# First attention of a fused two-block kernel: slot exponentials, square root, spreads and slot transposes at other places of a pair

## The chip, the cores and the metric

The kernel runs on one core of one Trainium2 chip. The metric is the device time in microseconds (us) of one execution of the whole program. Engines: TensorE (PE; PEld is its weight load) does matrix products and transposes into PSUM, VectorE (DVE) and ScalarE (ACT) read PSUM and on-chip memory, GpSimd (POOL) reads on-chip memory only, SyncE (SP) starts most DMAs. The engines run beside each other, each in the order of its own program, and wait for each other by semaphores.

## The reference, cut to what matters

The whole reference is two transformer blocks. The change touches the first attention of the first block: four heads of differential attention, and an attention with a compressed, a selected and a window branch, with eight query heads and two key heads. With 512 tokens the selected branch takes all blocks, so it is causal attention.

```
# differential: two softmaxes per head, subtracted, then root-mean-square norm
p = softmax(where(mask, q @ k.T, -inf));  pd = p[:, :, 0] - lam * p[:, :, 1]
o = rms_norm(pd @ v, subln_g) * (1.0 - lam_init)
# sparse: three branches, summed with gates
valid_c = cmp_end[None, :] <= tq[:, None]
pc  = softmax(where(valid_c, q @ kc.T, NEG)) * valid_c     # kc: 31 compressed keys
o_c = pc @ vc
o_s = softmax(causal(q @ ks.T)) @ vs;  o_w = softmax(window(q @ kw.T)) @ vw
out = g0 * o_c + g1 * o_s + g2 * o_w
```

## The kernel before

The attention is a loop of 12 steps (N_EVEN), here called pairs, since each works on two score matrices (e = 0, 1). Pairs 0 to 3 are the four differential heads (N_DIFF = 4): e are the two softmaxes. Pairs 4 to 11 are four slots of the sparse attention, each a pair with the selected keys and one with the window keys (`slot_of`: pair n has slot i = (n - 4) // 2 and kind (n - 4) % 2); e are the two key heads. Both pairs of a slot sum into one PSUM bank, OB0 or OB1 by turns (`even_bank`), and the compressed branch of the slot is added there in the second pair.

The 512 queries are four tiles t of 128, and tile t needs 128 (t + 1) keys. Each engine's order is written out by hand in a function, and every engine works on two pairs at once:

- TensorE (`even_tensor`): `scores(n + 1, t)` for the next pair, `turn(n, k)` (transposes of the scaled probabilities into bank TR0 or TR1 by turns), and `attended(n - 1)` (the product with the values) for the pair before. A turn waits until the copy of the turn two before has freed its bank. `spread(i)` is a product that spreads the reciprocal roots of a head over all rows, `square_sums(n)` sums squares.
- VectorE (`even_vector`): `least(n + 1, t)` copies the scores out of PSUM with the mask and keeps the minimum (L1045), `invert` inverts the sums (L1068, L1070), `copy(n, k)` copies turned probabilities out of TR (L1090; L1085 for a slot's compressed ones), `means` (L1095), `normed(i)` (L1100) multiplies a head by the spread roots, `mixed_low(i)` (L1106) makes the low part of a slot's result.
- ScalarE (`even_scalar`): `exp(n + 1, t)` (L984), `scale(n)` (L991) of tile 3, staging copies (L974), `use(n - 1)` (L999, L1002 or L1004), which waits until `attended(n - 1)` is done, `normed_high` (L1008), and the square root of all heads' means (L1023), once.
- GpSimd (`even_gpsimd`): scales tiles 0 to 2 and makes low parts.

At places between these steps each engine does work of the compressed branch, from a dictionary with keys (pair, place). For slot i (i = 0 to 3): VectorE `masked` and `least_cmp(i)` (mask, minimum, L3208 and L3209), ScalarE `cmp_exp(i)` (L2840, 128 x 248 values), VectorE `scaled_cmp(i)` (sum, inverse, gate, scaling, L3219 to L3224), TensorE turn "cmp" (L872, four transposes), VectorE's copy (L1085), and in `attended` of the slot's second pair the product with the compressed values (L910). VectorE does `least_cmp(i)` at the end of pair 4 + i and `scaled_cmp(i)` in the middle of pair 5 + i. These two places are the same in both kernels.

`even_turns(n)` lists the turns of a pair, with the slot's turn at its place; `comes(n)` is 1 where it stands inside the pair. FIRST_CMP sets from which pair on. Before, the slot's turn 0 is the last of pair 5, and turns 1 to 3 are the third turn of pairs 7 to 9.

Of the kernel before, what the change touches and what calls it, by code (L numbers as in the profile page):

```python
# [127 lines left out]
def build(nc, A, out, debug=None):  # L128
# [84 lines left out]
    with ctx:  # L213
# [577 lines left out]
        TURNS_DIFF = [(t, (0,)) for t in range(TT)]  # L791
        KST = Wl[:, 0:2, :].rearrange("p a (b n) -> p (a b) n", b=2)

        FIRST_CMP = 5

        def even_turns(n):
            if n < N_DIFF:
                return TURNS_DIFF
            if n == FIRST_CMP:
                return TURNS + [("cmp", 0)]  # L800
            return TURNS[:2] + [("cmp", n - FIRST_CMP - 1)] * comes(n) + TURNS[2:]

        def comes(n):
            return 1 if FIRST_CMP + 1 < n < FIRST_CMP + 5 else 0

        def turns_until(n):
            return sum(len(even_turns(m)) for m in range(n))
# [36 lines left out]
        def even_tensor(pe, between):  # L844
# [44 lines left out]
            def attended(n):  # L889
                if n < 0:  # L890
                    return
                pe.wait_ge(even_copied, turns_until(n + 1))
                ps = even_bank(n)
                if n < N_DIFF:
                    if n:
                        pe.wait_ge(even_means, n)
                    for b in range(TT):
                        mm = nc.tensor.matmul(ps[:, b * P:S], lhsT=V[:, b, n * P:(n + 1) * P], rhs=PTE[n % 2][:, 0, b, b * P:S],
                                              start=(b == 0), stop=(b == 3))
                else:  # L900
                    i, kind = slot_of(n)
                    if kind == 0:
                        if i == 0:
                            pe.wait_ge(even_means, N_DIFF)
                        else:
                            pe.wait_ge(even_normed, i)
                        if i >= 2:
                            pe.wait_ge(even_mix_lo, i - 1)
                    else:
                        nc.tensor.matmul(ps[:, :], lhsT=vcc[:, :], rhs=wide[0:HD, 28 + i, :], start=False, stop=False)  # L910
                    for b in range(TT):
                        for e in range(2):
                            c = 512 + kind * P + e * HD
                            mm = nc.tensor.matmul(ps[e * HD:(e + 1) * HD, b * P:S], lhsT=V[:, b, c:c + HD], rhs=PTE[n % 2][:, e, b, b * P:S],
                                                  start=(kind == 0 and b == 0), stop=(kind == 1 and b == 3))
                mm.then_inc(even_out, 1)
# [24 lines left out]
                scores(0, t)  # L941
            then(-1, 3)
            for n in range(N_EVEN):
                scores(n + 1, 0)
                scores(n + 1, 1)
                turn(n, 0)
                turn(n, 1)
                c = comes(n)
                attended(n - 1)
                then(n, 0)  # L950
                if c:
                    turn(n, 2)
                then(n, 1)
                scores(n + 1, 2)
                turn(n, 2 + c)
                if n >= N_DIFF:
                    turn(n, 3 + c)
# [4 lines left out]
                then(n, 3)  # L962
                if 1 <= n <= N_DIFF:
                    square_sums(n - 1)
                if n >= 5 and n % 2:
                    spread((n - 5) // 2)
            attended(N_EVEN - 1)

        def even_high(act, items):
# [6 lines left out]
        def even_scalar(act, between):  # L976
# [35 lines left out]
            for n in range(N_EVEN):  # L1012
# [5 lines left out]
                use(n - 1)  # L1018
                if (n, 0) in between:
                    between[n, 0]()  # L1020
                if n == 5:
                    act.wait_ge(even_inverse, 1)
                    nc.scalar.activation(rmsq[:, 1, :], rmsq[:, 0, :], ACT.Sqrt).then_inc(even_roots, 1)  # L1023
                exp(n + 1, 2)
                exp(n + 1, 3)
                if (n, 1) in between:
                    between[n, 1]()
                if n >= 7 and n % 2:
                    normed_high((n - 7) // 2)
            for n in range(2):  # L1030
# [4 lines left out]
        def even_vector(dve, between):  # L1035
# [75 lines left out]
            combine(0, 0)  # L1111
            combine(0, 1)
            for n in range(N_EVEN):
                if 2 <= n < 2 + N_DIFF:
                    means(n - 2)
                if n == 5:
                    dve.wait_ge(even_means, N_DIFF)
                    nc.vector.reciprocal(rmsq[:, 0, :], rmsq[:, 0, :]).then_inc(even_inverse, 1)
                least(n + 1, 0)
                if (n, 0) in between:  # L1120
                    between[n, 0]()
# [2 lines left out]
                if n < N_DIFF:  # L1124
                    combine(n, 2)
                    combine(n, 3)
                copy(n, 0)
                copy(n, 1)
                if n >= N_DIFF - 1:
                    invert(n + 1, 0)  # L1130
                if (n, 1) in between:
                    between[n, 1]()
                c = comes(n)
                if c:
                    copy(n, 2)
                least(n + 1, 2)
                copy(n, 2 + c)
                if n >= N_DIFF:
# [9 lines left out]
                if n >= N_DIFF:  # L1148
                    for k in range(4 + c, len(even_turns(n))):
                        copy(n, k)  # L1150
                if n >= 6 and n % 2 == 0:
                    mixed_low((n - 6) // 2)
                    normed((n - 6) // 2)
                if (n, 2) in between:
                    between[n, 2]()
            normed(3)
# [1528 lines left out]
        def _(act):  # L2685
# [151 lines left out]
            def cmp_exp(i):  # L2837
# [1 line left out]
                pcv = PC.rearrange("p i t g n -> p (i t g) n")[:, 8 * i:8 * i + 8, 0:N_CMP]  # L2839
                nc.scalar.activation(pcv, pcv, ACT.Exp, scale=-1.0).then_inc(s_smalla, 1)  # L2840

            even_scalar(act, {(1, 0): cmp_hidden_out, (1, 1): cmp_bias, (2, 0): cmp_tanh, (5, 0): lambda: cmp_exp(0), (6, 0): lambda: cmp_exp(1),
                             (7, 0): lambda: cmp_exp(2), (8, 0): lambda: cmp_exp(3)})
            out_splits("out0", 2)
            norm_to_products("out0", "x1", "mlp0", True)
            relu("mlp0")
# [536 lines left out]
```

## Time and profile before

| what | value |
|---|---|
| median of 3 executions | 1940.48 us (1939.13 to 1941.56) |
| profiled execution | 1938.45 us, span 1936.8 us |
| TensorE busy | 1869.3 us, 97% of the span |
| VectorE busy | 1182.5 us, 61% |
| ScalarE busy | 770.1 us, 40% |
| GpSimd busy | 584.4 us, 30% |
| mean granted TensorE clock | 0.991 |
| first attention | about 131 to 270 us |

The profile is of one execution. Its span is the time from the first to the last instruction, the execution's own time is 1.65 us longer. A granted clock of 1.0 is TensorE's full rate. Shares of busy time are means over many stages; what an edit in one stage is worth is seen in the waits of that stage. In the timeline a row's number in brackets is the time for which the engine stood idle ahead of it, with what ended that.

### The profile page before, as it was taken

How to read it: one execution, taken by the hardware profiler on the slowest of the kernel's cores; microseconds unless marked ns; L12 is line 12 of the kernel's file. 1: busy time of each engine (PE TensorE's matmuls, PEld its weight loads, DVE VectorE, ACT ScalarE, POOL GpSimd, SP SyncE). 2: the span in 40 equal slices, each digit the busy share in tenths (PEclk: the TensorE clock that was granted, in tenths of full speed). 3: DMA queues.
4: the chain of work that ended last, by engine and by line, in shares of the span. 5: the costliest groups of instructions: out<-in, count | busy, mean ns of one | idle time of the engine just before them, and what ended most of it. 6: DMA issues, size and time to landing. Idle time of an engine off the chain costs nothing.

```text
span 1936.8 us, 25430 instructions
## 1 busy us (share of the span) xinstructions
PE 1869.3 (97%) x9592; PEld 1523.7 (79%) x9592; DVE 1182.5 (61%) x2008; ACT 770.1 (40%) x1312; POOL 584.4 (30%) x442
## 2 busy tenths in 40 slices
PE   9999799999999999998999999998999999999997
PEld 7876568888888888766888888887887778888876
DVE  4568767752573542275785267454559788776766
ACT  4247543431332232384343133326445354343442
POOL 1234433100000010183210001015346257776740
PEclk9999899999999999999999999999999999999999
DMA  7321033643353123202264245411211233333344
GB/s 280 112 92 45 1 131 109 207 163 109 133 182 119 66 109 109 88 2 87 87 212 159 107 140 179 164 65 66 87 44 66 87 109 109 109 110 129 109 152 152
DMA packets 39391, 222.28 MB, mean 115 GB/s; under 512 B 5936, under 2 KB 6256, under 8 KB 18928
## 3 DMA queue, kind: packets, MB, share of 16 engines
q1 hardware_dynamic: 27616, 178.94, 25.9%
q0 software_dynamic: 11664, 41.80, 6.5%
q8 instruction: 76, 1.25, 0.3%
q14 instruction: 35, 0.29, 0.0%
HBM read 216.59 MB, written 2.10 MB: 113 GB/s over the span
## 4 chain that ended last, share of the span: by engine, by line
PE 76%; DVE 15%; ACT 3%; DMA 2%; issue 2%; POOL 2%; SPq 0%; POOLq 0%; ACTq 0%; DVEq 0%
PE G L416 36%; PE G L2581 7%; PE G L2469 6%; PE TR L2581 5%; PE OB L2581 4%; PE TR L416 2%; PE OB L416 2%; PE G L1652 2%; PE G L2490 2%; DMA KS_sb<-ada 1%; POOL weights_low L442 1%; PE TR L2469 1%; DVE stat_sb L3079 1%; PE OB L2469 1%; PE OB L1652 1%
## 5 line engine op out<-in xcount | busy, mean ns | idle before, releaser
L442 DVE TENSOR_TENSOR weights_low<-ring_sb,weights_high 128x1024 fp32r<-128x1024 f32 x206 | 255.6, 1245 | 379.3 <-ACT weights_high L436 379.3
L436 ACT ACTIVATE weights_high<-ring_sb 128x1024 fp32r<-128x1024 f32 (+1 forms) x312 | 322.1, 1037 | 409.3 <-PE OB L2581 131.4
L416 PE MATMUL G<-xt_high,weights_high 128*128 128x512 f32 (+2 forms) x1256 | 460.6, 367 | 5.6 <-DVE xt_low L1316 2.1
L416 PE MATMUL G<-xt_low,weights_high 128*128 128x512 f32 (+2 forms) x1256 | 457.9, 365 | 0.0
L416 PE MATMUL G<-xt_high,weights_low 128*128 128x512 f32 (+2 forms) x1256 | 457.8, 365 | 0.0
L442 POOL TENSOR_TENSOR weights_low<-ring_sb,weights_high 128x1024 fp32r<-128x1024 f32 (+1 forms) x106 | 262.3, 2486 | 331.1 <-ACT weights_high L436 331.0
L416 PEld LDWEIGHTS G<-xt_high,weights_high 128*128 128x128 f32 (+1 forms) x1256 | 233.7, 186 | 48.6 <-issue 6.8
L416 PEld LDWEIGHTS G<-xt_high,weights_low 128*128 128x128 f32 (+1 forms) x1256 | 233.7, 186 | 38.5
L416 PEld LDWEIGHTS G<-xt_low,weights_high 128*128 128x128 f32 (+1 forms) x1256 | 233.8, 186 | 38.0
L2359 POOL DMA_DIRECT2D KS_sb<-ada x64 | 33.8, 528 | 471.2 <-DVE og_sb L2937 471.2
L2198 DVE SCALAR_TENSOR_TENSOR KS_sb<-G,cols_sb,KS_sb 128x441 f32<-128x441 f32 (+2 forms) x160 | 110.5, 691 | 65.1 <-ACT KS_sb L1917 65.1
L2763 ACT ACTIVATE table_sb<-G 128x512 f32<-128x512 f32 x64 | 38.4, 599 | 199.0 <-PE G L416 199.0
L2198 DVE SCALAR_TENSOR_TENSOR wide_sb<-G,cols_sb,wide_sb 128x441 f32<-128x441 f32 (+2 forms) x160 | 110.4, 690 | 4.0 <-ACT wide_sb L1917 4.0
L2937 DVE SCALAR_TENSOR_TENSOR og_sb<-KS_sb,csil_sb,og_sb 128x512 f32<-128x512 f32 x112 | 84.0, 750 | 20.7 <-DMA KS_sb<-ada 15.7
L3007 DVE TENSOR_TENSOR table_sb<-table_sb 128x512 f32<-128x512 f32 x64 | 44.2, 691 | 74.0 <-ACT hidden_high L2765 74.0
L2581 PE MATMUL G<-weights_high,hidden_high 128*128 128x512 f32 x192 | 74.7, 389 | 0.0
L2581 PE MATMUL G<-weights_low,hidden_high 128*128 128x512 f32 x192 | 74.7, 389 | 0.0
L2581 PE MATMUL G<-weights_high,hidden_low 128*128 128x512 f32 x192 | 74.7, 389 | 0.0
L2469 PE MATMUL G<-weights_high,xt_high 128*128 128x512 f32 (+1 forms) x192 | 72.0, 375 | 2.4 <-DVE weights_low L442 1.5
L2469 PE MATMUL G<-weights_low,xt_high 128*128 128x512 f32 (+1 forms) x192 | 71.6, 373 | 0.0
L2469 PE MATMUL G<-weights_high,xt_low 128*128 128x512 f32 (+1 forms) x192 | 71.5, 373 | 0.0
L984 ACT ACTIVATE SC_sb<-SC_sb,mnp_sb 128x128 f32<-128x128 f32 (+3 forms) x72 | 40.0, 556 | 40.1 <-DVE mnp_sb L1045 39.8
(556 smaller groups left out, 3568.4 us busy)
## 6 DMA issues: line engine op xcount, KB each, us to landing
ring_sb<-chunks SPq DMA_DIRECT2D x155, 1024.0 KB, 4.9
KS_sb<-ada POOLq DMA_DIRECT2D x64, 512.0 KB, 4.2
wide_sb<-x_features SPq DMA_DIRECT2D x4, 512.0 KB, 8.8
X_sb<-slabs SPq DMA_DIRECT2D x1, 2048.0 KB, 14.3
ring_sb<-slabs SPq DMA_DIRECT2D x1, 2048.0 KB, 7.9
rows_sb<-ln_gain POOLq DMA_DIRECT2D x4, 512.0 KB, 5.2
rows_sb<-ln_bias POOLq DMA_DIRECT2D x4, 512.0 KB, 6.0
X_sb<-x SPq DMA_DIRECT2D x4, 512.0 KB, 8.8
```

The source lines that it names most:

```text
L416: mm = nc.tensor.matmul(out, lhsT=a, rhs=b, start=(3 * i + j == 0), stop=(3 * i + j == n - 1))
L436: nc.scalar.activation(Wh[:, n % 4, c], raw_quarter(Q)[:, c], ACT.Copy).then_inc(w_hi, 1)
L442: tt_(out=Wl[:, n % 4, c], in0=raw_quarter(Q)[:, c], in1=Wh[:, n % 4, c], op=ALU.subtract).then_inc(w_lo, 1)
L984: nc.scalar.activation(p, p, ACT.Exp, scale=-1.0, bias=mnp[:, n % 2, t, e:e + 1], accum_out=smp[:, n % 2, t, e:e + 1]).then_inc(even_exp, 1)
L1652: m = mm_(FED[t][half][:, :], lhsT=hidden_lhs(h, kind, k, t), rhs=w[:, s, c], start=(k == 0 and x == 0), stop=(k == 21 and x == 2))
L2198: stt(out=y, in0=ps, scalar=cols2[:, f:f + 1], in1=y, op0=ALU.mult, op1=ALU.add).then_inc(conv_steps, 1)
L2469: mm = nc.tensor.matmul(banks[t][:, 0:width], lhsT=a[:, T_], rhs=b[:, k, 0:width], start=(p == 0 and k == 0 and x == 0), stop=(p == 3 and ...
L2490: mm = nc.tensor.matmul(banks[t][:, :], lhsT=a[:, T_], rhs=b[:, k, :], start=(not more and p == 0 and k == 0 and x == 0), stop=(p == 3 and ...
L2581: mm = nc.tensor.matmul(BANKS[1 - first][t][:, :], lhsT=lh[:, n, T_], rhs=wx[:, k, :], start=(n == 0 and x == 0), stop=(n == 15 and x == 2))
L2763: nc.scalar.activation(act_buf[m % 2], G[m][:, :], ACT.Relu).then_inc(act_out, 1)
L2937: nc.vector.scalar_tensor_tensor(out=ogf, in0=w, scalar=c, in1=ogf, op0=ALU.mult, op1=ALU.add).then_inc(ada_steps, 1)
L3007: nc.vector.tensor_tensor(out=r, in0=r, in1=r, op=ALU.mult).then_inc(hid_steps, 1)
```

## The change

Arithmetic and the number of instructions stay as they are (7789 rows of TensorE and 1715 of VectorE in both). Places change:

- ScalarE: `cmp_exp(i)` moves from the first place of pair 5 + i (behind `scale` and `use`) to the second place of pair 4 + i (behind the last `exp`).
- ScalarE: the square root moves from the middle of pair 5 to its end, behind `cmp_exp(1)`.
- TensorE: the slot's turn i becomes the first turn of pair 6 + i, between `scores(n + 1, 0)` and `scores(n + 1, 1)`, and VectorE's copy of it the first copy of the pair. `attended(n - 1)` keeps its place behind two of the pair's own turns.
- TensorE: `spread(i)` moves from the end of pair 5 + 2i to the middle of pair 6 + 2i, behind `scores(n + 1, 2)`; spread(3) stays at the end of pair 11.
- VectorE: `means` and the reciprocal move to the end of the pair before, and `normed` goes ahead of `mixed_low`.

The diff, whole:

```diff
--- before.py
+++ after.py
@@ -791,17 +791,15 @@
         TURNS_DIFF = [(t, (0,)) for t in range(TT)]
         KST = Wl[:, 0:2, :].rearrange("p a (b n) -> p (a b) n", b=2)
 
-        FIRST_CMP = 5
+        FIRST_CMP = 6
 
         def even_turns(n):
             if n < N_DIFF:
                 return TURNS_DIFF
-            if n == FIRST_CMP:
-                return TURNS + [("cmp", 0)]
-            return TURNS[:2] + [("cmp", n - FIRST_CMP - 1)] * comes(n) + TURNS[2:]
+            return [("cmp", n - FIRST_CMP)] * comes(n) + TURNS
 
         def comes(n):
-            return 1 if FIRST_CMP + 1 < n < FIRST_CMP + 5 else 0
+            return 1 if FIRST_CMP <= n < FIRST_CMP + 4 else 0
 
         def turns_until(n):
             return sum(len(even_turns(m)) for m in range(n))
@@ -889,7 +887,7 @@
             def attended(n):
                 if n < 0:
                     return
-                pe.wait_ge(even_copied, turns_until(n + 1))
+                pe.wait_ge(even_copied, turns_until(n + 1) + (1 if n + 1 == FIRST_CMP else 0))
                 ps = even_bank(n)
                 if n < N_DIFF:
                     if n:
@@ -941,17 +939,19 @@
                 scores(0, t)
             then(-1, 3)
             for n in range(N_EVEN):
+                c = comes(n)
                 scores(n + 1, 0)
+                if c:
+                    turn(n, 0)
                 scores(n + 1, 1)
-                turn(n, 0)
-                turn(n, 1)
-                c = comes(n)
+                turn(n, c)
+                turn(n, 1 + c)
                 attended(n - 1)
                 then(n, 0)
-                if c:
-                    turn(n, 2)
                 then(n, 1)
                 scores(n + 1, 2)
+                if n >= 6 and n % 2 == 0:
+                    spread((n - 6) // 2)
                 turn(n, 2 + c)
                 if n >= N_DIFF:
                     turn(n, 3 + c)
@@ -962,8 +962,8 @@
                 then(n, 3)
                 if 1 <= n <= N_DIFF:
                     square_sums(n - 1)
-                if n >= 5 and n % 2:
-                    spread((n - 5) // 2)
+                if n == N_EVEN - 1:
+                    spread(3)
             attended(N_EVEN - 1)
 
         def even_high(act, items):
@@ -1018,13 +1018,13 @@
                 use(n - 1)
                 if (n, 0) in between:
                     between[n, 0]()
-                if n == 5:
-                    act.wait_ge(even_inverse, 1)
-                    nc.scalar.activation(rmsq[:, 1, :], rmsq[:, 0, :], ACT.Sqrt).then_inc(even_roots, 1)
                 exp(n + 1, 2)
                 exp(n + 1, 3)
                 if (n, 1) in between:
                     between[n, 1]()
+                if n == 5:
+                    act.wait_ge(even_inverse, 1)
+                    nc.scalar.activation(rmsq[:, 1, :], rmsq[:, 0, :], ACT.Sqrt).then_inc(even_roots, 1)
                 if n >= 7 and n % 2:
                     normed_high((n - 7) // 2)
             for n in range(2):
@@ -1111,11 +1111,7 @@
             combine(0, 0)
             combine(0, 1)
             for n in range(N_EVEN):
-                if 2 <= n < 2 + N_DIFF:
-                    means(n - 2)
-                if n == 5:
-                    dve.wait_ge(even_means, N_DIFF)
-                    nc.vector.reciprocal(rmsq[:, 0, :], rmsq[:, 0, :]).then_inc(even_inverse, 1)
+                c = comes(n)
                 least(n + 1, 0)
                 if (n, 0) in between:
                     between[n, 0]()
@@ -1124,15 +1120,12 @@
                 if n < N_DIFF:
                     combine(n, 2)
                     combine(n, 3)
-                copy(n, 0)
-                copy(n, 1)
+                for k in range(2 + c):
+                    copy(n, k)
                 if n >= N_DIFF - 1:
                     invert(n + 1, 0)
                 if (n, 1) in between:
                     between[n, 1]()
-                c = comes(n)
-                if c:
-                    copy(n, 2)
                 least(n + 1, 2)
                 copy(n, 2 + c)
                 if n >= N_DIFF:
@@ -1149,8 +1142,13 @@
                     for k in range(4 + c, len(even_turns(n))):
                         copy(n, k)
                 if n >= 6 and n % 2 == 0:
+                    normed((n - 6) // 2)
                     mixed_low((n - 6) // 2)
-                    normed((n - 6) // 2)
+                if 1 <= n <= N_DIFF:
+                    means(n - 1)
+                if n == N_DIFF:
+                    dve.wait_ge(even_means, N_DIFF)
+                    nc.vector.reciprocal(rmsq[:, 0, :], rmsq[:, 0, :]).then_inc(even_inverse, 1)
                 if (n, 2) in between:
                     between[n, 2]()
             normed(3)
@@ -2839,8 +2837,8 @@
                 pcv = PC.rearrange("p i t g n -> p (i t g) n")[:, 8 * i:8 * i + 8, 0:N_CMP]
                 nc.scalar.activation(pcv, pcv, ACT.Exp, scale=-1.0).then_inc(s_smalla, 1)
 
-            even_scalar(act, {(1, 0): cmp_hidden_out, (1, 1): cmp_bias, (2, 0): cmp_tanh, (5, 0): lambda: cmp_exp(0), (6, 0): lambda: cmp_exp(1),
-                             (7, 0): lambda: cmp_exp(2), (8, 0): lambda: cmp_exp(3)})
+            even_scalar(act, {(1, 0): cmp_hidden_out, (1, 1): cmp_bias, (2, 0): cmp_tanh, (4, 1): lambda: cmp_exp(0), (5, 1): lambda: cmp_exp(1),
+                             (6, 1): lambda: cmp_exp(2), (7, 1): lambda: cmp_exp(3)})
             out_splits("out0", 2)
             norm_to_products("out0", "x1", "mlp0", True)
             relu("mlp0")
```

On ScalarE, around the exponential of slot 0 (L2840, L2838 in the changed kernel) and the square root. L984 are the exponentials of the pairs' scores, L991 scales tile 3, rmsq_sb holds the mean squares. Before:

```order
L984 ACTIVATE SC_sb,smp_sb<-SC_sb,mnp_sb 128x512
L984 ACTIVATE ring_sb,smp_sb<-ring_sb,mnp_sb 128x512
L984 ACTIVATE SC_sb,smp_sb<-SC_sb,mnp_sb 128x128 x2
L984 ACTIVATE SC_sb,smp_sb<-SC_sb,mnp_sb 128x256 x2
L991 ACTIVATE SC_sb<-SC_sb,rsp_sb 128x512
L991 ACTIVATE ring_sb<-ring_sb,rsp_sb 128x512
L2840 ACTIVATE wide_sb<-wide_sb 128x8x31
L1023 ACT_TABLE_LOAD
L1023 ACTIVATE rmsq_sb<-rmsq_sb 128x16
```

In the changed kernel, the same stretch:

```order
L984 ACTIVATE SC_sb,smp_sb<-SC_sb,mnp_sb 128x512
L984 ACTIVATE ring_sb,smp_sb<-ring_sb,mnp_sb 128x512
L2838 ACTIVATE wide_sb<-wide_sb 128x8x31
L984 ACTIVATE SC_sb,smp_sb<-SC_sb,mnp_sb 128x128 x2
L984 ACTIVATE SC_sb,smp_sb<-SC_sb,mnp_sb 128x256 x2
L991 ACTIVATE SC_sb<-SC_sb,rsp_sb 128x512
L991 ACTIVATE ring_sb<-ring_sb,rsp_sb 128x512
L984 ACTIVATE SC_sb,smp_sb<-SC_sb,mnp_sb 128x384 x2
L984 ACTIVATE SC_sb,smp_sb<-SC_sb,mnp_sb 128x512 x2
```

The slot's exponential went up, ahead of the next pair's first four. The square root with its two table loads follows later, at the end of pair 5 and behind the next slot's exponential:

```order
L2838 ACTIVATE wide_sb<-wide_sb 128x8x31
L1027 ACT_TABLE_LOAD
L1027 ACTIVATE rmsq_sb<-rmsq_sb 128x16
L984 ACT_TABLE_LOAD
L984 ACTIVATE SC_sb,smp_sb<-SC_sb,mnp_sb 128x128
```

So the first four exponentials of pair 7 are the next work behind the second table load.

On TensorE, the end of pair 6 and the first half of pair 7: L859 are scores, L886 the pair's own transposes, L872 a slot's, L914 attended, L932 a spread. Before:

```order
L859 MATMUL G<-weights_low,xt_low 128x512 x6
L886 MATMUL TR<-table_sb,SC_sb 128x128 x8
L859 MATMUL G<-weights_low,staged_even 128x128 x6
L859 MATMUL G<-weights_low,staged_even 128x256 x6
L886 MATMUL TR<-table_sb,SC_sb 128x128
L886 MATMUL TR<-table_sb,ring_sb 128x128
L886 MATMUL TR<-table_sb,SC_sb 128x128 x2
L886 MATMUL TR<-table_sb,ring_sb 128x128 x2
L914 MATMUL OB<-XT_sb,wide_sb 64x512 x2
```

In the changed kernel (L857, L884, L870, L912 for the same lines):

```order
L857 MATMUL G<-weights_low,xt_low 128x512 x6
L884 MATMUL TR<-table_sb,SC_sb 128x128 x8
L857 MATMUL G<-weights_low,staged_even 128x128 x6
L870 MATMUL TR<-table_sb,wide_sb 64x128 x4
L857 MATMUL G<-weights_low,staged_even 128x256 x6
L884 MATMUL TR<-table_sb,SC_sb 128x128
L884 MATMUL TR<-table_sb,ring_sb 128x128
L884 MATMUL TR<-table_sb,SC_sb 128x128 x2
L884 MATMUL TR<-table_sb,ring_sb 128x128 x2
L912 MATMUL OB<-XT_sb,wide_sb 64x512 x2
```

The four transposes of the slot, which stood behind all of `attended`, now stand ahead of two pieces of the pair's own, and the second of those pieces uses the bank that the slot's copy has to free.

## Rows read from the trace of the kernel before

**Rows 1.** Windows, 187 to 270 us: busy time of each engine, PEclk, DMA share, GB/s.

```profile
...
187.00:270.00 83.00, 68.96 (x458) 44.48 (x459) 65.80 (x209) 48.42 (x129) 43.82 (x46) 0.92 0.00 1
...
```

**Rows 2.** Waits of VectorE, 130 to 270 us: total, times, longest.

```profile
...
DVE pcm_sb L3219 <- ACT wide_sb L2840: 7.7, 4, 3.3
...
```

**Rows 3.** Chain of waits, pieces of pairs 5 and 6: start, us, what.

```profile
...
188.90 1.94 ACT SC_sb L984 x8
...
207.12 0.60 ACT hidden_low L1004
...
208.05 0.42 DVE pcm_sb L3219
...
```

**Rows 4.** Timeline of VectorE, 188 to 256 us: start, us, instruction [idle before <- releaser].

```profile
...
188.62 0.24 DVE L1045 CUSTOM_DVE_ANT_0 SC_sb<-G,table_sb 128x128 f32<-128x128 f32 x1
...
189.97 1.02 DVE L1090 COPY X_sb<-TR 128x256 f32<-128x256 f32 x2
...
192.39 0.41 DVE L3219 TENSOR_REDUCE pcm_sb<-wide_sb 128x8 f32<-128x248 f32 x1 [1.12 <-ACT wide_sb L2840]
...
199.00 0.68 DVE L1085 COPY wide_sb<-TR 64x512 f32<-64x512 f32 x1 [0.62 <-PE TR L872]
...
201.65 0.29 DVE L1045 CUSTOM_DVE_ANT_0 SC_sb<-G,table_sb 128x128 f32<-128x128 f32 x1 [1.19 <-PE G L859]
...
209.36 0.55 DVE L1045 CUSTOM_DVE_ANT_0 SC_sb<-G,table_sb 128x384 f32<-128x384 f32 x1
...
215.69 0.29 DVE L1045 CUSTOM_DVE_ANT_0 SC_sb<-G,table_sb 128x128 f32<-128x128 f32 x1
...
221.71 0.54 DVE L1045 CUSTOM_DVE_ANT_0 SC_sb<-G,table_sb 128x384 f32<-128x384 f32 x1
...
226.78 0.28 DVE L1045 CUSTOM_DVE_ANT_0 SC_sb<-G,table_sb 128x128 f32<-128x128 f32 x1
...
234.50 0.54 DVE L1045 CUSTOM_DVE_ANT_0 SC_sb<-G,table_sb 128x384 f32<-128x384 f32 x1
...
240.97 0.28 DVE L1045 CUSTOM_DVE_ANT_0 SC_sb<-G,table_sb 128x128 f32<-128x128 f32 x1
...
245.34 0.56 DVE L1045 CUSTOM_DVE_ANT_0 SC_sb<-G,table_sb 128x384 f32<-128x384 f32 x1
...
249.65 0.28 DVE L1045 CUSTOM_DVE_ANT_0 SC_sb<-G,table_sb 128x128 f32<-128x128 f32 x1
...
254.79 0.56 DVE L1045 CUSTOM_DVE_ANT_0 SC_sb<-G,table_sb 128x384 f32<-128x384 f32 x1 [2.44 <-PE G L859]
...
```

**Rows 5.** Timeline of TensorE, 195 to 235 us.

```profile
...
195.65 0.63 PE L886 MATMUL TR<-table_sb,SC_sb 128*128 128x128 f32 x4 [2.23 <-DVE X_sb L1090]
...
221.93 0.52 PE L886 MATMUL TR<-table_sb,ring_sb 128*128 128x128 f32 x3 [2.48 <-DVE wide_sb L1085]
...
234.72 0.87 PE L886 MATMUL TR<-table_sb,SC_sb 128*128 128x128 f32 x3 [2.59 <-DVE wide_sb L1085]
...
```

**Rows 6.** Chain of waits, pieces of pairs 9 and 10.

```profile
...
248.09 0.89 PE OB L932 x8
...
250.68 1.05 PE OB L910 x2
251.73 2.31 PE OB L914 x16
254.03 0.76 PE G L859 x6
...
```

**Rows 7.** Timeline of ScalarE around the square root in pair 5.

```profile
...
192.38 1.28 ACT L1023 ACT_TABLE_LOAD   x1
...
195.20 0.61 ACT L984 ACTIVATE SC_sb<-SC_sb,mnp_sb 128x384 f32<-128x384 f32 x1
...
```

**Rows 8.** Windows of TensorE alone: busy time, PEclk, DMA share, GB/s.

```profile
...
196.00:206.00 10.00, 8.81 (x47) 0.66 0.00 0
236.00:246.00 10.00, 10.00 (x64) 0.74 0.01 2
...
```

## The prediction

> **What bounds the kernel now.** I read the table of windows first: the edit acts only between 187 and 270 us, the part of the first attention in which the compressed slots are computed. There TensorE is busy 69.0 of 83 us and its mean granted clock is 0.92 [rows 1], against 97% and 0.99 over the whole span. So this stage has something to give, at most the 14 us in which TensorE stands idle plus what the clock costs. Next the waits of VectorE in 130 to 270 us. The one that the edit names is VectorE before the sums of a slot's exponentials (L3219), released by ScalarE's exponential (L2840): 7.7 us in 4 times [rows 2]. The chain of waits tells why ScalarE is late: its slot exponential stands behind the copy of the attended bank (L1004), which can start only when the attended matmuls are done: 207.12 to 208.05 us [rows 3]. The timeline of VectorE gives the length of each pair. By "pair n" I mean loop step n; it starts when VectorE begins the first masked copy of pair n+1. Starts of pairs 5 to 10: 188.62, 201.65, 215.69, 226.78, 240.97, 249.65; in the middle of a pair stands the copy of the 384-wide scores, `least(n+1, 2)`: 209.36, 221.71, 234.50, 245.34 and 254.79 for pairs 6 to 10 [rows 4]. VectorE has hardly another gap there, so it sets the end of the stage as long as scores and transposes arrive in time. Everything below is therefore counted on VectorE, and TensorE is asked each time whether it is late.
>
> **Pairs 0 to 4.** The means of squares move from a pair's start to the end of the pair before: same place but for one small step. The reciprocal and the last means leave 0.4 us ahead of pair 5 and come back ahead of the masking: nothing. I count 0, since only steps inside one idle-free run of VectorE change places.
>
> **Pair 5 (the gain).** VectorE waited 1.12 us for ScalarE, at the pair's end 0.62 us for slot 0's transposes, copied them (0.68, some 0.60 back to back), and waited 1.19 us for scores that TensorE computed at its low clock [rows 4]. The exponential now stands a pair ahead, the transposes of slot 0 go to pair 6, and with them the spread no longer stands between the last transposes and the next scores. All four go: 1.12 + 0.62 + 0.60 + 1.19 = 3.53 us, pair 5 takes 13.03 - 3.53 = 9.5 us.
>
> **Pairs 6 to 9 (a new order on TensorE).** Here a slot's transposes go ahead of the pair's own, and the wait for their bank moves too: TensorE's second own transpose of the pair needs VectorE's copy of the slot transposes, and the attended matmuls, which before ran at once after two transposes, stand behind it. VectorE reaches that copy 1.35 us into a pair (188.62 to 189.97), the copy takes 0.60, and TensorE's start after such a copy came 0.2 later (L1085 ends at 221.7, TensorE goes on at 221.93 [rows 4, 5]): 2.15 us. Then follow four transposes, 0.56 (three took 0.52 [rows 5]); the attended matmuls, 2.31, and 1.05 more for the compressed ones in pairs 6 and 8; the 384-wide scores, 0.73 (0.76 [rows 6]), of which the first half is done some 0.1 before. So the middle copy can start 2.15 + 0.56 + 2.31 + 0.73 - 0.1 = 5.65 us into pairs 7 and 9 and 6.70 into pairs 6 and 8. Without any wait VectorE would be there about 5 us in (pair 7 of before less its wait). In the trace of before it started 7.71, 6.02, 7.72 and 4.37 us into pairs 6 to 9 [rows 4]. First halves: -1.0, -0.4, -1.0 and +1.3. Of the three waits for ScalarE in pairs 6 to 8 (7.7 less 1.12, so 6.6 us) only 2.4 us come back, since a wait for TensorE takes their place, and pair 9, which had none, loses 1.3.
>
> **Second halves.** The spread of the roots (0.89 [rows 6], 0.99 with its start) moves from between two pairs into the middle of pairs 6, 8 and 10, ahead of transposes that VectorE then waits for. VectorE's two middle copies end 0.96 after they start, at 7.66; the first transposes come at 6.8 + 0.99 + 0.4 = 8.2, so 0.55 is lost, and some 0.25 more before the last scores: +0.8 in pair 6. In pair 8 the same stands against about 0.9 us that the low clock cost there before: 0. Before, pair 6 to 8 took 6.33, 5.07, 6.47 us behind the middle [rows 4]. Results: pair 6 6.70 + 7.15 = 13.85 (14.04 before), pair 7 10.7 (11.09), pair 8 13.1 (14.19), pair 9 9.95 (8.68). Pair 10 starts its middle 4.8 instead of 5.14 us in and gets the spread: +0.4.
>
> **The square root.** Before it stood where nothing waited. Now it comes after slot 1's exponential, just ahead of the exponentials of pair 7. Two table loads and the root took 192.38 to 195.20, 2.82 us, and the four exponentials behind them 1.94 [rows 3, 7]. They end 0.4 + 2.8 + 1.95 = 5.2 us into pair 6; the inverse and the slot's sums and scaling behind it (1.3 of them from 208.05 to 209.36 [rows 3, 4], together some 2.0) put the middle copy at 7.2 instead of 6.7. The transposes that it is followed by are due only at 8.2 because of the spread, so this is hidden: 0. If that cover were gone it would cost 0.5. The Trainium skill (ScalarE: Activation LUTs, What ACT_TABLE_LOAD costs) has a drain of about 1.38 us behind each load, 2.66 us for a switch. That speaks against the change: the sum would be 2.6 us higher. The trace does not bear it out, with 2.82 us for both switches and the root.
>
> **Sum at full clock.** -3.5 (pair 5) - 0.2 - 0.4 - 1.1 + 1.3 + 0.4 = -3.5 us. The last pair keeps its chain: normed a little earlier, but its transposes wait for GpSimd's scaling behind the same inverse. The next stage is products from weights long loaded and shifts whole.
>
> **What the clock does to it.** TensorE's granted clock was 0.66 in 196 to 206 us and 0.74 in 236 to 246 [rows 8], between levels 1.0 (2.4 GHz) and 0.5 (1.2 GHz): some 6.8 us at the lower one each time ((1 - 0.66) x 2 x 10). Ahead of the first TensorE had stood idle 2.23 us, ahead of the second 2.59; a gap of 2.48 was followed by none [rows 5]. Those gaps go, but the new order makes others: in each of pairs 6 to 9 TensorE has issued its next scores and one transpose and stands until 2.15 us into the pair. A gap is these 2.15 us, plus VectorE's steps behind its last copy of the pair before (2.0 us ahead of pair 7: low parts, normed values, a minimum), less what TensorE does meanwhile (the slot's transposes, scores and a transpose, some 1.3, which themselves wait for a bank): about 2.0, 3.2, 2.0 and 2.4 us as estimates. What follows each is just the chain of 3.6 us (4.65 in pairs 6 and 8) for which VectorE waits. At half clock that costs up to 3.4 us (half of 6.8), down to nothing where the slow stretch lies in other work (as 197 to 203 us in pair 5 and 6, which cost VectorE 1.19). I take 3.0, near the upper end since here nothing covers it, and one such fall, behind the longest gap. The Trainium skill (TensorE: Matmul & The Clock Gate, HAM oscillation — how this bites in real kernels) tells of a kernel whose clock fell again in every turn of a loop with idle between bursts. By that all four gaps would count, and the change would lose; the trace has two falls in three gaps over 2 us.
>
> **Forecast.** -3.5 + 3.0 = -0.5 us. The profiled execution took 1938.45 us (span 1936.8), 2.03 below the median of 1940.48; on the median 1940.0. 0.2%, about what a measurement of this kernel can tell from no change, is 3.9 us: faster means under 1936.6, slower over 1944.4.
>
> **Rivals.** (A) No fall of the clock: the sum at full clock, 1937.0. For it: the gap at 219.45 to 221.93 had none. Against: the gap ahead of pair 7's chain is longer than any in the trace. (B) The waits go and nothing takes their place: if TensorE's attended matmuls aren't as late as I work out, the 7.7 us, the 1.2 of the copies and the 1.19 go, less 0.6: 9.5 us, 1931.0. For it: TensorE has idle time; against: the wait of a transpose for its bank, which is in the code. (C) Slower: the clock falls in two or more of the gaps, surely in pairs 7 and 9. Two falls cost 6 to 7 us, net +3, 1943.5; three +6.5, 1947. It decides when a second fall lies on the chain behind a gap. For it: four gaps of 2 us or more, against three before. (D) The edit doesn't do what it says: the exponentials still wait, since slot i+1's minimum is ready only at the end of the pair. They have a whole pair of time after it, so VectorE doesn't see it; then the time would be the old one plus the losses, 1944.
>
> **Chances.** Forecast (one fall) 0.40, A 0.24, B 0.12, C 0.20, D 0.04. Faster by over 0.2% takes B and half of A and a little of the forecast: 0.26. Slower takes the upper half of C, most of D and a little of the forecast's error of 1.5 us: 0.18. Range: 1934 to 1945 leaves out B and the three falls.
>
> **What would show it.** In the new profile: VectorE's wait on L2840's result gone (it would be under 0.5 us in all); VectorE's waits for scores (L857 then) of 0.3 us or more in each of pairs 6 to 9, and TensorE idle 2 us or more before transposes, released by the copy of slot transposes; pair 5 at 9.5 us and pair 9 longer than before; the table loads directly ahead of four exponentials, with VectorE waiting about 1.9 us for them in pair 6, repaid in the same pair; and the granted clock under 1 in one stretch behind 205 us. I would be wrong if the attended matmuls of pairs 6 to 9 started at the pair's beginning, or if VectorE were found waiting in pairs 0 to 4.

## The result, and the profile after

| | before | changed |
|---|---|---|
| median, 19 executions each | 1940.48 us (1936.04 to 1946.95) | 1943.94 us (1941.17 to 1948.2) |
| ratio to before | | 1.0022, 95% interval 1.0013 to 1.0031 |
| profiled execution | 1938.45 us | 1941.17 us, span 1939.4 us |

The changed kernel is slower: the ratio is 1.0022, and the medians are 3.5 us apart; forecast was 1940.0, a gain of 0.5. The time lies in the range, its sign is the other one, that of rival C. The profiled execution of the changed kernel is the fastest of its 19, so a median one may hold more than its profile shows.

The waits of VectorE, 187 to 265 us, in the changed kernel (total, times, longest):

```profile
DVE SC_sb L1045 <- PE G L857: 13.5, 8, 3.4
DVE XT_sb L1090 <- PE TR L884: 2.5, 5, 0.9
DVE X_sb L1090 <- PE TR L884: 1.9, 2, 0.9
DVE rsp_sb L1068 <- ACT ring_sb L984: 1.1, 1, 1.1
```

The 7.7 us of waits for the slot exponentials [rows 2] are gone, all of them. In their place VectorE waits 13.5 us for scores, which before were 4.4 us in the same window. The timeline of VectorE gives pair starts and middles as in [rows 4]:

```profile
188.73 0.28 DVE L1045 CUSTOM_DVE_ANT_0 SC_sb<-G,table_sb 128x128 f32<-128x128 f32 x1
...
197.71 0.28 DVE L1045 CUSTOM_DVE_ANT_0 SC_sb<-G,table_sb 128x128 f32<-128x128 f32 x1
...
202.97 0.18 DVE L1068 RECIPROCAL rsp_sb<-smp_sb 128x4 f32<-128x4 f32 x1 [1.09 <-ACT ring_sb L984]
...
208.06 0.56 DVE L1045 CUSTOM_DVE_ANT_0 SC_sb<-G,table_sb 128x384 f32<-128x384 f32 x1 [3.43 <-PE G L857]
...
215.15 0.28 DVE L1045 CUSTOM_DVE_ANT_0 SC_sb<-G,table_sb 128x128 f32<-128x128 f32 x1
...
222.55 0.56 DVE L1045 CUSTOM_DVE_ANT_0 SC_sb<-G,table_sb 128x384 f32<-128x384 f32 x1 [1.76 <-PE G L857]
...
227.63 0.28 DVE L1045 CUSTOM_DVE_ANT_0 SC_sb<-G,table_sb 128x128 f32<-128x128 f32 x1
...
236.24 0.56 DVE L1045 CUSTOM_DVE_ANT_0 SC_sb<-G,table_sb 128x384 f32<-128x384 f32 x1 [2.44 <-PE G L857]
...
242.56 0.28 DVE L1045 CUSTOM_DVE_ANT_0 SC_sb<-G,table_sb 128x128 f32<-128x128 f32 x1
...
249.91 0.56 DVE L1045 CUSTOM_DVE_ANT_0 SC_sb<-G,table_sb 128x384 f32<-128x384 f32 x1 [3.03 <-PE G L857]
...
254.22 0.28 DVE L1045 CUSTOM_DVE_ANT_0 SC_sb<-G,table_sb 128x128 f32<-128x128 f32 x1
```

Differences of the starts are the pair lengths. Pair 5 takes 8.98 us, and pairs 6 to 9, each with one wait for scores ahead of its middle copy, 17.44, 12.48, 14.93 and 11.66. TensorE's timeline shows what is ahead of those scores: a gap before the transposes that wait for a bank, and slow attended matmuls (L912):

```profile
194.28 0.63 PE L884 MATMUL TR<-table_sb,SC_sb 128*128 128x128 f32 x4 [0.71 <-DVE X_sb L1090]
...
196.57 0.99 PE L870 MATMUL TR<-table_sb,wide_sb 128*64 128x128 f32 x4 [0.71 <-DVE X_sb L1090]
...
200.05 1.09 PE L884 MATMUL TR<-table_sb,SC_sb 128*128 128x128 f32 x4 [0.93 <-DVE wide_sb L1085]
...
203.07 4.23 PE L912 MATMUL OB<-X_sb,wide_sb 128*64 128x512 f32 x16
...
217.37 0.66 PE L884 MATMUL TR<-table_sb,SC_sb 128*128 128x128 f32 x2 [3.09 <-POOL SC_sb L1174]
...
218.38 3.41 PE L912 MATMUL OB<-XT_sb,wide_sb 128*64 128x512 f32 x16
...
229.85 0.63 PE L884 MATMUL TR<-table_sb,SC_sb 128*128 128x128 f32 x4 [1.84 <-POOL SC_sb L1174]
...
232.11 3.38 PE L912 MATMUL OB<-X_sb,wide_sb 128*64 128x512 f32 x16
...
244.78 0.66 PE L884 MATMUL TR<-table_sb,SC_sb 128*128 128x128 f32 x2 [2.32 <-POOL SC_sb L1174]
...
245.80 3.36 PE L912 MATMUL OB<-XT_sb,wide_sb 128*64 128x512 f32 x16
```

The same 16 matmuls took 2.31 in [rows 6]. The releaser named, GpSimd, is not the one: in pair 7 its scaling of the tiles that this transpose reads had ended at 209.0 us, and the gap ends at 217.37, 0.14 us after VectorE's copy of the slot transposes (216.55 to 217.23). Windows of TensorE alone (busy time, granted clock, DMA share, GB/s) on these matmuls:

```profile
197.00:207.00 10.00, 9.07 (x31) 0.51 0.00 0
217.00:222.00 5.00, 4.63 (x22) 0.66 0.00 0
230.00:235.00 5.00, 5.00 (x18) 0.66 0.02 3
244.00:249.00 5.00, 4.22 (x20) 0.66 0.00 0
```

The clock fell to its lower level (1.2 GHz) four times: for some 10.2 us from 196.6 to 206.9, and for 3.4 us each ((1 - 0.66) x 2 x 5) in pairs 7, 8 and 9, 20.5 us against 13.7 before. The three short falls begin in or within 1 us behind the gap ahead of the transpose that waits for the slot copy. The long one doesn't: it begins 1.1 us before pair 6 starts (197.71), behind two gaps of 0.71 us in pair 5, and ahead of pair 6's own gap. The slot transposes at 196.57 already take 0.99 us instead of 0.60:

```profile
196.00:196.50 0.50, 0.00 (x0) 1.00 0.00 0
196.50:197.00 0.50, 0.43 (x3) 0.62 0.00 0
```

### The profile page after: what moved, and what is told of

Its sections match the earlier page's. It is cut to its first block, busy times and chain, and to the rows that moved or that the text cites. A ratio compares the mean times of both kernels' runs of the same rounds, so it can differ in the third digit from the quotient of the medians.

```text
span 1939.4 us, 25430 instructions
## 1 busy us (share of the span) xinstructions
PE 1870.5 (96%) x9592; PEld 1520.6 (78%) x9592; DVE 1181.4 (61%) x2008; ACT 770.1 (40%) x1312; POOL 585.7 (30%) x442
## 4 chain that ended last, share of the span: by engine, by line
PE 76%; DVE 15%; POOL 2%; DMA 2%; ACT 2%; issue 2%; SPq 0%; POOLq 0%; ACTq 0%; DVEq 0%
PE G L416 36%; PE G L2579 7%; PE G L2467 6%; PE TR L2579 5%; PE OB L2579 4%; PE TR L416 2%; PE OB L416 2%; PE G L1650 2%; PE G L2488 2%; DMA KS_sb<-ada 1%; POOL weights_low L442 1%; PE TR L2467 1%; DVE stat_sb L3077 1%; PE OB L2467 1%; PE OB L1650 1%
## 5 line engine op out<-in xcount | busy, mean ns | idle before, releaser
L984 ACT ACTIVATE SC_sb<-SC_sb,mnp_sb 128x128 f32<-128x128 f32 (+3 forms) x72 | 39.9, 554 | 34.0 <-DVE mnp_sb L1045 33.9
## 6 DMA issues: line engine op xcount, KB each, us to landing
X_sb<-slabs SPq DMA_DIRECT2D x1, 2048.0 KB, 13.7
```

What stands on the lines that cost most here:

```text
L984: nc.scalar.activation(p, p, ACT.Exp, scale=-1.0, bias=mnp[:, n % 2, t, e:e + 1], accum_out=smp[:, n % 2, t, e:e + 1]).then_inc(even_exp, 1)
```

## The experiments

Theory 1: the new order leaves TensorE idle ahead of the transpose that waits for the slot copy, puts attended matmuls and scores behind the gap, and the clock falls in it. Theory 2: the moved square root and spreads are the loss. "Stage" below is the sum of pairs 5 to 9 in the profile, 61.0 us before and 65.5 in the changed kernel. Each median stands beside that of before on the same chip. Where a run is compared with the changed kernel's 1943.94, the two were measured apart; before alone moves by 1.0 us between those times (1939.48 to 1940.48).

**The attended matmuls first** (changed kernel, pairs 7 to 9):

```diff
                 turn(n, c)
+                if c and n > FIRST_CMP:
+                    attended(n - 1)
                 turn(n, 1 + c)
-                attended(n - 1)
+                if not c or n == FIRST_CMP:
+                    attended(n - 1)
```

> The changed kernel, with one step of TensorE moved: in pairs 7 to 9 the attended matmuls run ahead of the transposes that wait for the copy of the slot's transposes. Theory 1 (TensorE stands idle ahead of that transpose, the attended matmuls and the scores are late behind it, and its clock falls in the gap): the idle time of 3.1 and 2.3 us in pairs 7 and 9 is filled, the granted clock falls in pair 6 at most, pairs 7, 8 and 9 take some 10.3, 13 and 9 us instead of 12.5, 14.9 and 11.7; time 1936.5 to 1938. Theory 2 (the square root ahead of the exponentials and the spreads in the middle of pairs cost the time): nothing changes, 1943 to 1945.

Measured 1939.7 against 1939.65 (ratio 0.9997, 0.9982 to 1.0012), stage 61.0. Pairs 7 and 9 came out at 10.17 and 8.09 us, as theory 1 says. Pair 8 didn't: 16.69 instead of 13, with some 10 us at the low clock (224.6 to 234.9). The median missed the 1936.5 to 1938 expected. So the step gives 4 us, and the falls are not bound to the gap removed; what set off that one, behind gaps of 1.47 and 0.71 us, is open; the earlier step wasn't tried in other pairs.

**One part alone: the exponentials ahead** (kernel before):

```diff
-(5, 0): lambda: cmp_exp(0), (6, 0): lambda: cmp_exp(1), (7, 0): lambda: cmp_exp(2), (8, 0): lambda: cmp_exp(3)
+(4, 1): lambda: cmp_exp(0), (5, 1): lambda: cmp_exp(1), (6, 1): lambda: cmp_exp(2), (7, 1): lambda: cmp_exp(3)
```

> The kernel before, with one part of the change alone: the slot exponentials a pair ahead on ScalarE; all orders on TensorE and VectorE and the square root stay as before. Theory 1: VectorE's 7.7 us of waits for the slot exponentials go and little takes their place, since the attended matmuls keep their early place; pairs 5 to 8 get shorter by some 1.1, 1.9, 1.1 and 2.7 us, and with shorter gaps of TensorE the clock falls once at most: 1931 to 1935. Theory 2 says the same. Theory 3 (the early exponential itself delays the next pair's exponentials on ScalarE and gives nothing): 1940 to 1942.

Measured 1931.44 against 1939.65, ratio 0.995 (0.9932 to 0.9969), stage 49.75: pairs 9.92, 11.51, 9.57, 10.57, 8.18. This one step is worth 8 us in the medians, about as much as the waits. In the profiles the stage is 11.3 us shorter, more than the 7.7 us of waits: the two falls of the kernel before are gone too, and no run separates the two gains. Waits of VectorE, and the granted clock over the stage:

```profile
DVE SC_sb L1045 <- PE G L859: 3.6, 2, 2.4
DVE X_sb L1090 <- PE TR L886: 2.1, 2, 1.8
DVE wide_sb L1085 <- PE TR L872: 0.6, 2, 0.5
DVE rsp_sb L1068 <- ACT ring_sb L984: 0.4, 1, 0.4
```

```profile
187.00:265.00 78.00, 70.17 (x499) 1.00 0.06 17
```

The clock no longer falls here (0.87 in the changed kernel in the same window). Theory 3 is out. So the change holds a gain of 8 us and losses of some 12.5 (1943.94 to 1931.44).

**Filler in the gap.** Score products that are computed again and overwritten (20 a pair):

```diff
+                            for _ in range(again):      # 10 in pairs 6 to 9, t = 1
+                                nc.tensor.matmul(score_bank(n, e, t), ..., start=True, stop=True)
```

> The changed kernel with 20 more score products (64 rows, 128x256) in each of pairs 6 to 9, put into the gap ahead of the waiting transpose, their results overwritten: 1.7 us of work a pair that fills the gap and computes nothing. Theory 1: TensorE's clock stays at 1.0 in most of these pairs, attended matmuls take 2.3 us again instead of 3.4 to 4.2, and the time falls by most of 8.9 us, to 1935 to 1938. If the falling clock is not what costs the time (theory 2): the same or up to 3 us more, 1943 to 1947.

Measured 1941.51 against 1939.65 (1.0006, 0.9989 to 1.0024), stage 61.3. No stretch at the low clock, but 2.4 us of gain and not 6 to 9, and its interval overlaps that of the changed kernel (1.0013 to 1.0031): the filler stood ahead of the scores of tile 1, for which VectorE then waited. That put a cost of its own into the run, so I moved it:

```diff
+                for _ in range(12 if comes(n) and k == 1 else 0):
+                    nc.tensor.matmul(TR[at % 2][:, 0:P], lhsT=ident, rhs=ident, start=True, stop=True)
```

> The changed kernel with 12 products of the identity (128x128) in each of pairs 6 to 9, behind the scores and ahead of the pair's own first transposes, written to a bank that these overwrite: 1.6 us of TensorE work in the gap, which delays nothing but that transpose (in the run with score products as filler VectorE waited some 1.4 us a pair for the scores behind them). Theory 1 (clock and gap): the granted clock stays at 1.0 in pairs 6 to 9, their lengths are 14.2, 10.7, 13.1 and 10 us as summed in the prediction at full clock, 8.5 us less than the changed kernel: 1934.5 to 1937. If the clock is not the cause: 1942 to 1946.

Measured 1938.22 against 1939.48 (0.9994, 0.9982 to 1.0007), stage 59.1, granted clock 1.00. 5.7 us less than the changed kernel; I expected 8.5. A product of this kind is two instructions, so the filler took 2.8 us a pair, not 1.6, and delayed the transpose in pair 6 (14.75 us). The same with transposes, `nc.tensor.transpose(TR[at % 2][:, 0:P], ident, ident)` in place of the product:

> As the run with 12 identity products, but the 12 are transposes of the identity: the same shape and time on TensorE. It asks whether the kind of work matters for the granted clock. If transposes hold the clock as products do: no stretch at the low clock in pairs 6 to 9. If they don't: falls in two or more of the pairs, and attended matmuls of 3.4 us.

One execution, 1934.87 us, stage 57.5. TensorE, and its clock over the stage:

```profile
210.35 1.53 PE L882 MATMUL TR<-table_sb 128*128 128x128 f32 x12
213.89 0.41 PE L886 MATMUL TR<-table_sb,SC_sb 128*128 128x128 f32 x2 [1.79 <-POOL SC_sb L1176]
...
214.45 2.37 PE L914 MATMUL OB<-XT_sb,wide_sb 128*64 128x512 f32 x16
```

```profile
187.00:265.00 78.00, 67.76 (x494) 1.00 0.00 1
```

The filler is 1.5 us, a gap of 1.79 remains, and the attended matmuls take 2.37 again. Pairs 5 to 9 took 8.97, 14.06, 10.99, 13.28 and 10.21 us; the prediction's sum at full clock has 9.5, 13.85, 10.7, 13.1 and 9.95. Timed:

> The kernel with 12 transposes of the identity in each of pairs 6 to 9, timed. Its first profiled execution had no stretch at the low clock in these pairs and took 1934.9 us. Theory 1: the median is 5 to 8 us under that of the changed kernel, 1936 to 1939, since the falling clock was worth most of the loss. If that one execution was luck: 1941 or more.

Measured 1937.89 against 1940.02 (0.9991, 0.9982 to 1.0), 6.05 us under the changed kernel. This profile has one fall, of 3.4 us from 198.5 us, pair 6 is 14.86 instead of 14.06, and the stage 58.5. Two fillers are clear of the changed kernel by their intervals, and the granted clock of the whole program, which is on record for every execution, goes with them: 0.986 to 0.991 in the 19 of the changed kernel, 0.992 to 0.996 in the 12 of each of these two. TensorE work that computes nothing makes the kernel faster, with the clock back and the attended matmuls at 2.37 us; I know no other explanation than the clock.

That holds for the falls of pairs 7 to 9. The filler of pair 6 starts behind the point at which the long fall of the changed kernel began, with the same 0.71 us gap ahead of it and no fall:

```profile
196.48 0.60 PE L870 MATMUL TR<-table_sb,wide_sb 128*64 128x128 f32 x4 [0.71 <-DVE X_sb L1092]
```

So the filler can't have kept that fall away; whether it comes differs between executions.

**The slot copy one step earlier:**

```diff
                 least(n + 1, 0)
+                if c:
+                    copy(n, 0)
...
-                for k in range(2 + c):
+                for k in range(c, 2 + c):
```

> The changed kernel, with VectorE's copy of the slot's transposes one step earlier in pairs 6 to 9: behind the first masked copy instead of behind the second. Theory 1: the transpose that waits for it starts 1.0 us sooner, the gap of TensorE gets 1 us shorter, the middle copy starts 1 us sooner in each of the four pairs, and with the shorter gap the clock falls less often: 1936 to 1940. Theory 2: no difference, 1943 to 1945.

Measured 1938.04 against 1939.65, ratio 0.9983 (0.9969 to 0.9997), stage 55.4. Its one fall (3.4 us) follows the longest gap; compare pairs 6, 7 and 9:

```profile
200.22 0.63 PE L884 MATMUL TR<-table_sb,SC_sb 128*128 128x128 f32 x4 [0.87 <-DVE wide_sb L1085]
201.83 2.37 PE L912 MATMUL OB<-X_sb,wide_sb 128*64 128x512 f32 x16
...
213.39 0.41 PE L884 MATMUL TR<-table_sb,SC_sb 128*128 128x128 f32 x2 [2.12 <-DVE wide_sb L1085]
213.95 4.07 PE L912 MATMUL OB<-XT_sb,wide_sb 128*64 128x512 f32 x16
...
237.39 0.41 PE L884 MATMUL TR<-table_sb,SC_sb 128*128 128x128 f32 x2 [1.35 <-DVE wide_sb L1085]
237.95 2.37 PE L912 MATMUL OB<-XT_sb,wide_sb 128*64 128x512 f32 x16
```

Here the gap names its releaser rightly, the slot copy (L1085). The gaps of pairs 7 to 9 are each some 1 us shorter, and the median is 5.9 us under the changed kernel, the gaps' own time and the clock's together.

**Square root and spreads back** (changed kernel):

```diff
                 scores(n + 1, 2)
-                if n >= 6 and n % 2 == 0:
-                    spread((n - 6) // 2)
...
-                if n == N_EVEN - 1:
-                    spread(3)
+                if n >= 5 and n % 2:
+                    spread((n - 5) // 2)
```

with the square root again ahead of `exp(n + 1, 2)` in pair 5.

> The changed kernel with the square root again in the middle of pair 5 and the spreads again at the ends of pairs 5, 7, 9 and 11. Theory 2 (these two cost the time): VectorE's waits of 1.1 us for ScalarE and 0.4 us for transposes in pairs 6, 8 and 10 go and most of the loss with them: 1937 to 1940. Theory 1: 0.8 us in each of pairs 6, 8 and 10 comes back, the gaps and the falls of the clock stay: 1941 to 1943.

Measured 1941.53 against 1939.48 (1.0013, 1.0 to 1.0026), stage 64.3 with the clock falling in the same four pairs: 2.4 us less than the changed kernel, as theory 1 says, though the intervals overlap. In the profiles the part of pairs 6 and 8 behind the middle copy takes 6.34 and 5.57 us, in the changed kernel 7.09 and 6.32: 0.75 us for each spread. Theory 2 holds for at most this part. **The opposite, on the faster base:** exponentials ahead, plus the moved square root and spreads, orders as before:

> The kernel before with three parts of the change: the slot exponentials ahead, the square root at the end of pair 5 and the spreads in the middle of pairs 6, 8 and 10; the orders of transposes and attended matmuls stay as before. It asks what the root and the spreads cost where TensorE's late scores don't cover them. Theory 1: the four exponentials of pair 7 end 5.2 us into pair 6, the middle copy starts at 7.2 instead of 5.2, +2 us, and the spreads +0.5 to 0.8 in each of three pairs, against the run with the exponentials alone: 1933 to 1936. Rival (both are covered in any order): 1931 to 1932.

Measured 1932.01 against 1940.02, ratio 0.9967 (0.9955 to 0.998), stage 52.2. With nothing to cover it the root costs VectorE 2.86 us and pair 6 takes 13.18 us instead of 11.51:

```profile
206.38 0.18 DVE L1070 RECIPROCAL rsp_sb<-smp_sb 128x4 f32<-128x4 f32 x1 [2.86 <-ACT ring_sb L986]
```

Behind the middle copy pair 6 takes 6.33 us as without the spread, so here the spread costs nothing; pair 8 is 0.5 us longer. Stage +2.5 us, but the median is only 0.6 over that of the exponentials alone, measured apart from it; medians don't tell the two apart. It lies nearer the rival's 1931 to 1932 than the 1933 to 1936 expected.

**The new orders without the early exponentials** (only the dictionary put back):

> The changed kernel with the slot exponentials back at their old place on ScalarE: the new orders alone. Theory 1: the new order is the loss and the exponentials the gain; the exponential stands behind the attended matmuls, which are now later, so VectorE waits for it again in pairs 5 to 8, 1 to 2 us each: 1946 to 1952. If the early exponentials were worth nothing under the new order (VectorE waits for the scores anyway): 1943 to 1945.

Measured 1949.67 against 1939.48, ratio 1.0061 (1.0038 to 1.0084), stage 68.9. VectorE's waits:

```profile
DVE pcm_sb L3217 <- ACT wide_sb L2838: 11.5, 3, 5.4
DVE SC_sb L1045 <- PE G L857: 8.1, 3, 3.1
```

As expected: the exponentials behind later attended matmuls cost 11.5 us of waits. The early exponentials are worth 5.7 us even under the new order.

**A faster version.** Exponentials ahead, orders as before, and in pairs 6, 8 and 10 `scores(n + 1, 2)` ahead of `attended(n - 1)`:

> The kernel before with the slot exponentials a pair ahead, and one more step: in pairs 6, 8 and 10 TensorE computes the 384-wide scores ahead of the attended matmuls, for which VectorE waited 1.2 and 2.4 us in pairs 8 and 10 of the run with the exponentials alone. Theory 1 (VectorE sets the end where TensorE's scores are in time): 2 to 3 us less than that run, 1928 to 1930. Rival: ScalarE and the transposes behind the attended matmuls get late instead and the time stays at 1931 to 1932.

Measured 1929.33 against 1940.02, ratio 0.9953 (0.994 to 0.9966): the fastest run here, 10.7 us under before. Against the exponentials alone (0.995, 0.9932 to 0.9969) the intervals overlap, and the profiles don't show that the added step gains: the stage takes 49.9 us against 49.75, and from the start of pair 5 to the last root-scaled product it is 66.1 against 66.3. VectorE's longest wait for scores falls from 2.4 to 1.5 us, but transposes are late instead (2.3 us). That is the rival, so the gain here is that of the early exponentials; the step's own is not shown.

## Why the prediction was wrong

- **The bound, the waits of L3219, pair 5.** Right. The waits for L2840's result are 0, pair 5 is 8.98 us (9.5 worked out).
- **The wait that takes their place.** Right, its place and its size: at full clock the filler kernel shows 57.5 us for pairs 5 to 9, worked out were 57.1. The gaps of pairs 7 to 9 are 3.09, 1.84 and 2.32 us, estimated were 3.2, 2.0 and 2.4; pair 6 has 0.93 instead of 2.0, with TensorE already slow ahead of it. VectorE waits in each of pairs 6 to 9 for scores behind attended matmuls.
- **The square root.** Hidden in the changed kernel: 1.09 us of waiting was repaid behind late scores. It was said to cost 0.5 without that cover; the run with the cover gone shows a wait of 2.86 us and the middle copy 6.85 us into pair 6 instead of 5.18, 1.7 us: the uncovered cost was reckoned against a middle at 6.7, which holds under the new order only.
- **Spreads.** The +0.8 a pair is of the size seen under the new order, 0.75 in each of pairs 6 and 8; under the old one it was 0 and 0.5.
- **The clock: this step failed.** "I take 3.0 ... and one such fall, behind the longest gap." The profile has four falls, three behind the gaps of pairs 7 to 9 and a long one that begins in pair 5, where the sum had no fall at all. Stage of the changed kernel less that at full clock: 65.5 - 57.5 = 8.0 us, where 3.0 were booked; by pair 3.4, 1.5, 1.65 and 1.45. In the medians the filler gives back 6.05. So the price of one fall was put too high for three of them and the number far too low. With 8.0 in place of 3.0 the sum is -3.5 + 8.0 = +4.5, beside +3.5 measured. 4.6 of the 8.0 belong to the falls in pairs 7 to 9; the 3.4 of pair 6 belong to a fall that the filler kernel's two profiles show once not at all and once for 3.4 us instead of 10.2, and what sets it off is open. Rival C named the mechanism and its direction, with a chance of 0.20. Its 1943.5 was for two falls at 3 to 3.5 us each; that it meets the measured time, and that the time stayed in the range, is in part luck: four falls at that price would have made 12 us or more. Its rule of the Trainium skill (TensorE: Matmul & The Clock Gate, HAM oscillation — how this bites in real kernels), a fall in every turn of a loop with idle between bursts, is what this trace shows in pairs 7 to 9, and I gave two falls in three old gaps as a reason against it, though the new gaps come in a row, one a pair.
- **A reading.** The 6.8 us at the low clock "each time" hold, but (1 - 0.66) x 2 x 10 gives them only for the first fall of before; 0.74 in 236 to 246 us gives 5.2, since that fall begins ahead of the window, at 234.35 us.
- **Forecast at full clock (A)** wasn't reached, and **rival B** is out: the gain of 9.5 us is there only where the attended matmuls keep their place (8.2 us in the run with the exponentials alone). **D** is out by the vanished waits. On the drain behind a table load the trace after agrees with the one before: load, root and load took 198.25 to 201.07, 2.82 us again.

What stays open: the stage ends 5.2 us later than before, by the last root-scaled product at 271.35 [before 266.18], while profiled executions are 2.7 apart and medians 3.5. Other stages differ between executions by as much: pair 5 starts between 188.2 and 192.0 us in these profiles, and in several, that of the exponentials alone too, pair 3 takes 10.17 us instead of 8.40, with a granted clock of 0.94 in 131 to 187 us against 1.00. So only the medians weigh the whole.

## What to carry to other kernels

When an edit moves the long matmuls behind a wait, work out the idle time that this opens on TensorE in every turn of the loop, and price it with the clock: here each recurring gap of some 2 to 3 us cost about 1.5 us beyond its length. The new orders turned a gain of 8 us into a loss of 3.5, and some 6 of those 12 us were the clock's. Try the parts of a change one at a time: one part, the early exponentials, held all the gain. To see whether the clock is what costs, fill the gap with work that computes nothing; if the kernel gets faster and the granted clock of its executions is higher, it is. Look where each fall begins, too: one that begins ahead of the gap is not the gap's.

## What was not expected of the hardware

- Gaps of 1.84 to 3.09 us, one a pair, each had a fall behind them, in three pairs of three; a fourth and longer fall began behind two gaps of 0.71 us. In the run with the slot copy earlier a fall behind a gap of 2.12 us came with gaps of 0.86 to 1.35 beside it that brought none. A gap of 1.79 us behind 1.53 us of filler transposes brought none either. [rows 5] of before have a gap of 2.48 us without a fall: the length of a gap alone doesn't decide.
- With 12 transposes (1.53 us) in each gap the clock was 1.0 over the stage in one profile; in a second of the same kernel one fall of 3.4 us remained, which began ahead of the filler.
- A product of the identity, 128x128, is two instructions of some 0.12 us each, a transpose of it one.
